# Where the lows of the output projections' first weight blocks are made, and which queue asks for nine bias transfers

### What does this kernel compute?

```python
x = x + diff_attention(h, w_qkv, ...)        # 8 heads x 2 softmaxes; o = rms_norm(o, g); return o @ w_o
x = x + conv_ffn(rms_norm(x, g), w_up, ...)
x = x + mla_attention(h, w_in, ...)          # 16 heads; return o @ w_o
x = x + conv_ffn(rms_norm(x, g), w_up, ...)
...                                          # final norm, then a short convolution and a PEER layer
x = x + _windowed_gqa(_rmsnorm(x, g), w_qkv, sink, w_o, rel_bias)
#   logits = where(valid, q @ k.T / 8 + bias[head, k - q], -1e30); softmax with a sink; return o @ w_o
x = x + _peer(_rmsnorm(x, g), w_q, subkeys, u, v)   # all 16,384 experts streamed, twice in the program
```

### Which lines change?

VectorE makes no low of the output projection's blocks ahead of the closing any more, and one (block 0) right behind it; the lows of blocks 1 and 2 then follow in `wide`, behind the low parts of the transposed result. ScalarE's program keeps its three highs where they were. The nine bias transfers of heads 4 to 15 leave ScalarE's queue, where they stood between the qkv linear and the attention; the SP queue now issues them behind the loads of the qkv weights and ahead of those of the output projection.

```diff
+        def bias_heads(engine, n):
+
+            for x in range(3):
+                src = bass.AP(dtab.tensor, 4 * n * 512 + P * (2 - x), [[1, P], [512, 4], [1, P]])
+                engine.dma_start(gbias[:, x, 4 * n:4 * n + 4, :], src).then_inc(S(f"bias_in{n}"), 16)
...
@@ ScalarE's program
-            def bias_heads(n):
-
-                for x in range(3):
-                    src = bass.AP(dtab.tensor, 4 * n * 512 + P * (2 - x), [[1, P], [512, 4], [1, P]])
-                    act.dma_start(gbias[:, x, 4 * n:4 * n + 4, :], src).then_inc(S(f"bias_in{n}"), 16)
-
-            bias_heads(0)
+            bias_heads(act, 0)
             rows_linear("gqa_qkv", [([2] * 4, 512, 0)] * 3, lambda t, g: gqkv[:, t, g * 512:(g + 1) * 512])
-            for n in range(1, 4):
-                bias_heads(n)
             attention(gqa)
...
@@ VectorE's program, attention(a)
-                splits_to(plan[f"{nm}_wo"][0] + AHEAD)
                 oview = a.O.rearrange("p t (h e) -> p t h e", e=a.e)
                 if a is da:
                     dve.wait_ge(S("da_sq_made"), 2 * DA_H)
...
                         V.tensor_tensor(oview[:, t], oview[:, t], r, ALU.mult).then_inc(S("da_o_made2"), 1)
+                    splits_to(plan["da_wo"][0] + 1)
                     return
...
                 V.tensor_copy(rstd[:, 4:5], rstd[:, 0:1]).then_inc(S(f"{nm}_o_made2"), 2)
+                splits_to(plan[f"{nm}_wo"][0] + 1)
...
@@ the SP queue's program
             even("gqa_qkv", I["attn_w_qkv_2"][0], 3)
+            sp.wait_ge(split_used, plan["gqa_qkv"][0] + 4)
+            sp.wait_ge(S("table_out"), 16)
+            for n in range(1, 4):
+                bias_heads(sp, n)
             wide("gqa_wo", I["attn_w_o_2"][0], KD)
```

### What did one profiled run look like?

One profiled execution on the slowest core, in us unless ns is written; L12 is line 12 of the kernel. 1 busy time (PEld: TensorE's weight loads), 2 busy tenths in 40 slices (PEclk: granted clock), 3 DMA queues, 4 the chain that ended last, 5 costly groups with the idle time before them and its releaser, 6 DMA issues.

```text
span 2733.9 us, 44351 instructions
## 1 busy us (share of the span) xinstructions
PE 2563.1 (94%) x14322; PEld 2225.2 (81%) x14322; DVE 2004.5 (73%) x3586; ACT 1298.7 (48%) x1920; POOL 765.3 (28%) x770
## 2 busy tenths in 40 slices
PE   7879997899899998999999999789998999999998
PEld 6679875798789887888888888669887888888887
DVE  6768756687557998577777777567997577777776
ACT  4656546565444155444444444564165444444443
POOL 0300003000000201255555555130101255555554
PEclk9999999899999999999999999999999999999999
DMA  6146641366554412666666666424413666666664
GB/s 196 47 128 181 191 133 43 116 184 190 157 169 155 140 62 93 195 186 187 185 190 187 189 185 184 131 71 146 146 55 108 192 185 190 187 189 185 189 189 144
DMA packets 169934, 422.53 MB, mean 155 GB/s; under 512 B 13373, under 2 KB 65981, under 8 KB 169582
## 3 DMA queue, kind: packets, MB, share of 16 engines
q1 hardware_dynamic: 162080, 414.40, 49.6%
q10 hardware_dynamic: 7758, 6.85, 0.8%
HBM read 419.06 MB, written 2.13 MB: 154 GB/s over the span
## 4 chain that ended last, share of the span: by engine, by line
PE 83%; DVE 9%; ACT 3%; issue 3%; DVEq 1%; POOL 1%; DMA 0%; ACTq 0%; POOLq 0%; SPq 0%
PE PS L449 18%; PE PS L451 18%; PE PS L450 18%; PE PS L676 13%; PE PS L677 7%; PE PS L757 6%; DVE oh L1934 3%; DVE oh L1931 1%; PE PS L785 1%; DVE lo L1367 1%; PE PS L604 1%; DVEq L1934 1%; PE PS L732 1%; ACT arena L982 1%; DVE arena L1504 0%
## 5 line engine op out<-in xcount | busy, mean ns | idle before, releaser
L1367 DVE TENSOR_TENSOR lo<-raw,hi 128x1024 fp32r<-128x1024 f32 x724 | 1080.1, 1516 | 533.6 <-ACT hi L913 531.6
L913 ACT ACTIVATE hi<-raw 128x1024 fp32r<-128x1024 f32 x724 | 756.1, 1053 | 345.0 <-PE PS L451 330.9
L676 PE MATMUL PS<-xx,hi 128*128 128x512 f32 x1568 | 559.7, 397 | 0.0
L677 PE MATMUL PS<-xx,lo 128*128 128x256 f32 x1568 | 440.2, 281 | 0.0
L449 PE MATMUL PS<-hi,Ah 128*128 128x512 f32 x1024 | 404.5, 395 | 12.3 <-DVE lo L1367 7.1
L451 PE MATMUL PS<-hi,Al 128*128 128x512 f32 x1024 | 405.2, 396 | 0.0
L450 PE MATMUL PS<-lo,Ah 128*128 128x512 f32 x1024 | 404.7, 395 | 0.0
L676 PEld LDWEIGHTS PS<-xx,hi 128*128 128x128 f32 x1568 | 294.8, 188 | 71.1
L449 PE MATMUL PS<-xx,hi 128*128 128x256 f32 x1152 | 329.9, 286 | 2.5 <-DVE xx L1415 2.5
L450 PE MATMUL PS<-xx,hi 128*128 128x256 f32 x1152 | 328.8, 285 | 0.0
L451 PE MATMUL PS<-xx,lo 128*128 128x256 f32 x1152 | 328.7, 285 | 0.0
(11 more groups left out here) (222 smaller groups left out, 3554.6 us busy)
## 6 DMA issues: line engine op xcount, KB each, us to landing
raw<-in_peer_u SPq DMA_DIRECT2D x256, 512.0 KB, 3.6
raw<-in_peer_v SPq DMA_DIRECT2D x256, 512.0 KB, 4.4
raw<-in_ffn_w_up SPq DMA_DIRECT2D x88, 512.0 KB, 3.6
raw<-in_ffn_w_down SPq DMA_DIRECT2D x44, 512.0 KB, 4.0
raw<-in_peer_w_q SPq DMA_DIRECT2D x32, 512.0 KB, 3.9
raw<-in_da_w_qkv SPq DMA_DIRECT2D x24, 512.0 KB, 3.9
raw<-in_conv_w_in SPq DMA_DIRECT2D x24, 512.0 KB, 3.6
raw<-in_attn_w_qkv SPq DMA_DIRECT2D x12, 512.0 KB, 4.5
```

The costliest lines, as they stand in the source:

```text
L676: pe.matmul(both, hi[:, s, w], xx[:, :, k, :], start=k == 0, stop=False)
L677: m = pe.matmul(both[:, 0, :], lo[:, s, w], xh[:, k, :], start=False, stop=k == KD - 1)
L913: cp.activation(hi[:, s, 0:size], raw[:, s, 0:size], ACT.Copy).then_inc(hi_made, 1)
L1367: V.tensor_tensor(lo[:, s, 0:size], raw[:, s, 0:size], hi[:, s, 0:size].bitcast(F32), ALU.subtract).then_inc(lo_made, 1)
```

### How fast was the old version?

| what | value |
|---|---|
| device time, median of 3 (lowest, highest) | 2737.14 us (2735.11, 2740.12) |
| profiled execution, its own time | 2735.65 us |
| its span | 2733.9 us |
| granted TensorE clock, mean | 0.979 |
| TensorE matmul busy | 2563.1 us, 94% |
| VectorE / ScalarE / GpSimd busy | 2004.5 (73%) / 1298.7 (48%) / 765.3 us (28%) |
| DMA | 422.53 MB, mean 155 GB/s |
| chain that ended last | PE 83%, DVE 9%, ACT 3%, issue 3% |
| TensorE idle before the transposes behind `da`, `mla`, `gqa` | 10.67, 6.47, 6.70 us |

### What did the forecast say?

Where the change acts, a chain through VectorE or ScalarE, not TensorE, was taken to bound the kernel. Gains of 3.1 + 2.9 + 1.75 + 3.3 less 0.8 gave 10.2 us: 2737.1 to 2727.0 us, range 2723.0 to 2732.0.

### What happened to the run time?

The kernel needs nearly the same time, 0.30% less.

| what | before | after |
|---|---|---|
| device time, median of 7 runs | 2737.14 us | 2727.66 us |
| lowest, highest | 2735.11, 2741.20 us | 2724.63, 2731.01 us |
| profiled execution, its own time / span | 2735.65 / 2733.9 us | 2724.63 / 2722.8 us |
| granted clock, mean | 0.979 | 0.980 |
| TensorE idle before the transposes of `da`, `mla`, `gqa` | 10.7, 6.5, 6.7 us | 8.8, 3.5, 3.8 us |

The medians lie 9.5 us apart. The ratio estimated over the runs is 0.9970, with a 95% interval from 0.9958 to 0.9982: 8.2 us, between 4.9 and 11.5 us. The profiled execution after the change is also the fastest of its seven, so the 11.1 us between the two spans is rather more than the change is worth.

What follows compares the result with a forecast made beforehand.

Steps and rivals of the forecast that it cites:

- The closing of `mla` and `gqa` can start with the last value matmul: Ends of `mla` and `gqa`: VectorE's closing begins with the values, not after three lows; 3.1 and 2.9 us.
- In `da` only 1.75 us go: End of `da`: ScalarE still makes three highs before its square root; only its 1.75 us wait for VectorE goes.
- The start of `gqa` gains 3.3 us of ScalarE's issuing: ScalarE issued nine transfers until 1755.9, while the matmuls it copies next ended at 1752.6; 3.3 us.
- The requests on SP hold nothing up: On SP the nine requests stand behind the qkv loads, and the loads behind them have long slack; no cost.
- Given back: Block 0's low fits VectorE's wait; block 1's comes 1.2 us after the low parts: 0.4 us each `da`, `gqa`.
- The sum: Gains at four places less the allowance: 3.1 + 2.9 + 1.75 + 3.3 - 0.8 = 10.2 us.
- The strongest way to slower: Two lows late in each projection cost 2.3 us three times, requests delay qkv loads 6.2 us: 2740 us, chance 0.03.

### Why was the prediction right, and which step was not?

The kernel became faster because TensorE waits less at four places where it stood idle, 11.0 us less in all. The change did two things to a kernel that is otherwise bound by TensorE. It took three lows (the remainders `raw - hi` of the projection's first weight blocks), 3.5 us together, out of VectorE's way ahead of each attention's closing, which is VectorE's last work on the attention's result. And it took nine transfer requests, 6.2 us, out of ScalarE's way at the start of the third attention (`gqa`). The forecast was 2727.0 us (2723 to 2732); measured were 2727.66 us against 2737.14 us. Its sum of 10.2 us gives 2726.9 us; the 2727.0 us is rounded.

With the lows alone moved the kernel took 2731.29 us, and with the requests alone moved 2732.72 us, both against 2736.72 us. The first is 5.4 us, where the gains named below for the three ends add up to some 7.7 us; the waits at the three ends were as short as with the whole change.

**The closing of `mla` and `gqa` can start with the last value matmul: 3.1 and 2.9 us.** This was right. The closing now starts 0.04 and 0.05 us behind those matmuls, and TensorE's wait before the transposes fell from 6.47 to 3.46 us and from 6.70 to 3.83 us.

**In `da` only 1.75 us go, as ScalarE still makes three highs ahead of its square root.** This was right (a high is ScalarE's rounded copy of a weight block): TensorE's wait fell from 10.67 to 8.81 us, 1.9 us. With the square root moved ahead of those highs the wait fell by another 2.5 us, to 6.3 us, so the highs were what held the root.

**The start of `gqa` gains 3.3 us of ScalarE's issuing.** This was right: the first score matmul came 3.2 us earlier behind the matmuls that turn the value rows, and the attention as a whole took 60.5 us from there and not 63.6 us. With the requests on SP but sent as late as before, ScalarE's copy of the turned values still followed its matmul at once and the time was 2727.06 us, so the cause is the engine that issues and not when the data travel.

**The requests on SP hold nothing up.** This was right: TensorE's waits between the third norm and the attention stayed the same to 0.1 us each, and the output projection's loads behind the requests were sent from 1731.5 us on and first used at 1803.0 us.

**Given back: block 1's low comes late and costs 0.4 us each in `da` and `gqa`.** This was the step that missed. The wait it describes exists, but its size and its places were others. In the changed kernel's trace only one wait for such a low shows, behind `da`, and it is one of TensorE's weight load:

```profile
153.58 0.19 PEld L455 LDWEIGHTS PS<-hi,xx 128*128 128x128 f32 x1 [0.27 <-DVE lo L1365]
```

Block 1 took 2.86 us there and 2.72 us before: 0.1 us was given back where 0.4 us was allowed, and nothing behind `gqa`. How late the low is depends on how fast TensorE gets through block 0. With the lows alone moved, block 0 behind `da` ran at the full clock, TensorE then stood idle for 0.45 us, and the two blocks took 0.8 us longer than before. Behind `mla`, for which nothing was allowed, the weight load waited 0.33 to 0.48 us in three of the four traces with the lows moved, those in which block 0 ran at the full clock.

Where the first block ran partly at the low level of TensorE's clock, it is itself longer. The view is busy time by stretch; the three stretches are the twelve matmuls of block 0 behind `da`, `mla` and `gqa`, and PEclk is the granted clock (1.00 is 2.4 GHz, 0.50 is 1.2 GHz). First before the change, then after:

```profile
152.27:155.13 2.86, 2.86 (x15) 2.35 (x13) 2.84 (x7) 2.10 (x5) 0.00 (x0) 1.00 0.00 0
494.50:498.51 4.01, 4.01 (x15) 3.22 (x13) 2.86 (x6) 1.79 (x4) 0.00 (x0) 0.69 0.00 0
1824.94:1827.79 2.85, 2.85 (x16) 2.34 (x15) 2.65 (x6) 1.88 (x5) 0.00 (x0) 1.00 0.00 0
```

```profile
150.26:153.58 3.32, 3.32 (x14) 2.50 (x12) 3.32 (x8) 2.16 (x5) 0.00 (x0) 0.85 0.14 57
487.99:491.37 3.38, 3.38 (x15) 2.77 (x13) 3.18 (x7) 1.79 (x4) 0.00 (x0) 0.83 0.17 70
1811.76:1815.44 3.68, 3.68 (x14) 2.97 (x13) 3.48 (x7) 1.80 (x4) 0.00 (x0) 0.76 0.17 69
```

The three blocks took 9.7 us together before and 10.4 us after, with the slow one behind `mla` before and all three slower after. A slower first block is also what gave block 1's low its time: behind `gqa` it was made by about 1814.7 (the lows began at 1813.51 and four took 4.62 us), and TensorE asked for it at 1815.44. At 2.85 us a block TensorE would have asked at 1814.61, about 0.1 us too early. That is an estimate from these rows.

Across the six profiled executions the first blocks took 9.7 and 9.4 us where the waits before the transposes were long (before; bias requests alone moved), and 10.4, 10.1, 10.8 and 10.1 us where they were short: 0.8 us more on average, of which some 0.2 us is TensorE held up by the late low. That the mean has the size of the allowance is luck. Nor is it shown that the shorter wait slows the first block: behind the long waits three of six first blocks ran below the full clock (granted 0.69, 0.77 and 0.95), behind the short ones eight of twelve (0.67 to 0.85).

**The sum.** The four places gave 11.0 us in the traces where 11.05 was forecast. The transposes behind them took 0.2 us more than before, the first blocks 0.7 us and the late low 0.1 us. That leaves 10.0 us, inside the interval of 4.9 to 11.5 us around the measured difference. The rest is less than the runs can tell: low stretches of the clock fall elsewhere in each execution. One example: from 360 to 385 us of the span the granted clock was 0.93 before and 1.00 after, while from 164 to 185 us it was 1.00 before and 0.92 after. In 23 runs of the kernel before, the fastest (2730.26 us) had a mean granted clock of 0.982 and the slowest (2742.30 us) one of 0.974. The Trainium skill (TensorE: Matmul & The Clock Gate, section "What's actually happening") says that the number of matmuls at the low clock varies from run to run of the same kernel. The spread of the mean clock over those 23 runs agrees, and it is why medians of many runs, and waits at the place itself, were needed to judge 3 us in 2,700.

**The strongest way to slower**, that late lows and late qkv loads together cost more than the gain, did not come about in either part. The late low cost 0.1 us in the changed kernel, and 0.8 us at the worst place of any trace, where 2.3 us at each of three places was the fear. ScalarE waited 4.4 us for the qkv weights' loads in the stretch ahead of the third attention, and 4.3 us before.

### What carries over to other kernels?

In a kernel that is 94% TensorE-bound, look at the few places where TensorE is idle for microseconds and ask what stands in program order ahead of the work it waits for, on each engine of the chain. Work of that engine which nobody needs yet (a split of later weights, the issue of a transfer) is moved behind, and its gain is the gap between when the inputs were ready and when the engine got to them, no more: where a second engine has the same kind of work in front, as ScalarE's highs in `da`, only part comes. Work that is moved behind can in turn come late: here the low of block 1 did in all four places where block 0 ran at the full clock. Several transfers in a row are better asked for by an engine that does not compute, if what stands behind them in its queue has time: here the weights asked for behind the requests were first used 72 us later.

### What did the runs show of the hardware?

A DMA request is not free for the engine that issues it: nine requests of 256 KB took 6.1 to 6.2 us of ScalarE's stream, 0.68 to 0.69 us each. The copy behind them started 5.55 to 5.66 us after ScalarE's last work ("issue" in the rows), of which some 3.3 us were lost, as its input was ready by then. On SP the same nine took 6.5 us when little else moved and 7.9 us beside the qkv weights' loads.

Shortening TensorE's idle time from 6.5 or 6.7 to 3.5 or 3.8 us did not keep its clock up. The sixteen transposes behind each wait ran almost wholly at 1.2 GHz either way (granted 0.50 to 0.53 before, 0.50 after, at all three ends). So the gain at such a place is not to be counted with a warmer clock on top.
